# Choice of experts: rank products and one tile's candidate sums on GpSimd

**Trace summary.** The page is one execution under the profiler, slowest core; times in us unless marked ns, Lnnn a source line. Parts: engine busy times, 40 slices in busy tenths (PEclk is TensorE's granted clock), DMA queues, the critical chain, the costliest instruction groups (busy, mean ns, idle before and its releaser), DMA issues. The chain is left out here.

```text
span 3249.7 us, 47037 instructions
## 1 busy us (share of the span) xinstructions
PE 3078.0 (95%) x18562; PEld 2630.4 (81%) x18562; DVE 2111.1 (65%) x2716; ACT 1362.8 (42%) x1496; POOL 5.3 (0%) x8
## 2 busy tenths in 40 slices
PE   8999977899998999999899999999999999999998
PEld 6887876789777888777799878888888888877887
DVE  4656566555677545465479878745886468888744
ACT  4444443444344443345434434444333433334444
POOL 0000000000000000000000000000000000000000
PEclk9999988899999999999999999999999999999999
DMA  6454454145442555444444444455444554444554
GB/s 253 171 191 161 153 174 143 53 163 181 148 166 95 182 181 188 149 155 140 143 160 171 161 147 164 164 191 193 164 166 168 194 186 163 168 155 163 186 194 142
DMA packets 84985, 535.48 MB, mean 165 GB/s; under 512 B 9992, under 2 KB 13696, under 8 KB 28800
## 3 DMA queue, kind: packets, MB, share of 16 engines
q1 hardware_dynamic: 77248, 522.03, 46.0%
q10 hardware_dynamic: 7616, 11.78, 1.1%
HBM read 530.57 MB, written 3.15 MB: 164 GB/s over the span
## 5 line engine op out<-in xcount | busy, mean ns | idle before, releaser
L1946 DVE TENSOR_TENSOR w_lo<-raw,w_hi 128x2048 fp32r<-128x2048 f32 (+2 forms) x500 | 1130.2, 2261 | 960.5 <-ACT w_hi L1323 958.3
L1323 ACT ACTIVATE w_hi<-raw 128x2048 fp32r<-128x2048 f32 (+2 forms) x500 | 945.0, 1890 | 1143.2 <-PE ps L733 421.1
L1163 PE MATMUL ps<-hT,w_hi 128*128 128x512 f32 x1536 | 557.0, 405 | 1.6 <-DVEq L2761 0.8
L731 PE MATMUL ps<-w_hi,hT 128*128 128x512 f32 (+3 forms) x1344 | 523.6, 390 | 12.6 <-DVE w_lo L1946 10.8
L732 PE MATMUL ps<-w_lo,hT 128*128 128x512 f32 (+3 forms) x1344 | 514.6, 383 | 0.0
L733 PE MATMUL ps<-w_hi,hT 128*128 128x512 f32 (+3 forms) x1344 | 514.3, 383 | 0.0
L1165 PE MATMUL ps<-hT,w_lo 128*128 128x256 f32 x1536 | 431.9, 281 | 0.0
L1163 PEld LDWEIGHTS ps<-hT,w_hi 128*128 128x128 f32 x1536 | 289.8, 189 | 72.0 <-issue 1.6
L731 PEld LDWEIGHTS ps<-w_hi,hT 128*128 128x128 f32 x1344 | 254.9, 190 | 61.5 <-issue 15.0
L1201 PE MATMUL ps<-w_hi,c_hi 128*128 128x512 f32 x768 | 299.0, 389 | 3.8 <-DVE c_lo L2804 3.8
L1203 PE MATMUL ps<-w_hi,c_lo 128*128 128x512 f32 x768 | 298.8, 389 | 0.0
(11 more groups left out here) (277 smaller groups left out, 4039.1 us busy)
## 6 DMA issues: line engine op xcount, KB each, us to landing
raw<-in_w_u_t SPq DMA_DIRECT2D x128, 1024.0 KB, 4.7
raw<-in_w_v SPq DMA_DIRECT2D x128, 1024.0 KB, 5.3
raw<-in_w_in_2.0 SPq DMA_DIRECT2D x32, 1024.0 KB, 4.8
raw<-in_odd_w.0 SPq DMA_DIRECT2D x20, 1024.0 KB, 4.7
raw<-in_even_w.0 SPq DMA_DIRECT2D x20, 864.0 KB, 4.4
raw<-in_even_w.3608 SPq DMA_DIRECT2D x16, 1024.0 KB, 4.9
raw<-in_w_out.0 SPq DMA_DIRECT2D x16, 1024.0 KB, 4.8
raw<-in_w_out.1 SPq DMA_DIRECT2D x16, 1024.0 KB, 4.8
```

Of the source, the lines that this page charges most:

```text
L731: pe.matmul(o, hi, wh, start=(j + k == 0), stop=False)
L1163: pe.matmul(ps[:, s % 2, :], wh, hT[:, k].rearrange("p n t -> p (n t)"), start=(k == 0), stop=False, skip_group_check=True)
L1323: act.activation(w_hi[:, s % 2, 0:size], raw[:, s, 0:size], ACT.Copy).then_inc(hi_done, 1)
L1946: dve.tensor_tensor(w_lo[:, s % 2, 0:size], raw[:, s, 0:size], w_hi[:, s % 2, 0:size].bitcast(F32), ALU.subtract).then_inc(lo_done, 1)
```

**Starting point.**

| what | value |
|---|---|
| time, median of 3 runs | 3255.03 us (3254.67 to 3255.51) |
| profiled execution: its time | 3251.46 us |
| its span in the profile | 3249.7 us |
| TensorE busy | 3078.0 us, 95% |
| VectorE busy | 2111.1 us, 65% |
| ScalarE busy | 1362.8 us, 42% |
| GpSimd busy | 5.3 us, 8 instructions |
| granted TensorE clock, mean | 0.979 |

**Reference program.**

```python
def peer_ffn(h, w_pq, sub_keys_1, sub_keys_2, w_u, w_v):
    q = (hf @ w_pq).reshape(T, PEER_HEADS, 2, PEER_HALF)
    s1 = jnp.einsum('thd,kd->thk', q[:, :, 0], sub_keys_1).astype(jnp.float32)
    s2 = jnp.einsum('thd,kd->thk', q[:, :, 1], sub_keys_2).astype(jnp.float32)
    v1, i1 = lax.top_k(s1, PEER_TOPK)
    v2, i2 = lax.top_k(s2, PEER_TOPK)
    cand = (v1[..., :, None] + v2[..., None, :]).reshape(T, PEER_HEADS, PEER_TOPK * PEER_TOPK)
    sc, ci = lax.top_k(cand, PEER_TOPK)
    e1 = jnp.take_along_axis(i1, ci // PEER_TOPK, axis=-1)
    e2 = jnp.take_along_axis(i2, ci % PEER_TOPK, axis=-1)
    experts = e1 * PEER_KEYS + e2
    gates = jax.nn.softmax(sc, axis=-1).astype(h.dtype)
...
    u = jnp.take(w_u, ib, axis=0)
    a = jnp.einsum('td,tkd->tk', hb, u)
    c = gb * jax.nn.gelu(a)
    vv = jnp.take(w_v, ib, axis=0)
    return jnp.einsum('tk,tkd->td', c, vv)
```

**Change tried.** GpSimd does the four multiplications of the lookup, on two buffers `PICK`, and the candidate sums of the second tile, in a buffer of its own. VectorE keeps the comparisons and the adding up, and orders them so that a comparison of a later part stands between a comparison and its adding up. The steps of `choose()` become five fewer: the second tile's sums and four multiplications.

```diff
-    PICK = W(8192, 8, 256)
+    PICK = [W(8192 + 2048 * b, 8, 256) for b in range(2)]
+    CAND_1 = W(22528, 8, 256)
...
     @block.gpsimd
     def _(pool):
+
+        vv = V16[:, 1].rearrange("p (h j) k -> p h j k", j=2)
+        pool.wait_ge(v16_done, 1)
+        pool.tensor_tensor(CAND_1.rearrange("p h (a b) -> p h a b", a=16),
+                           vv[:, :, 0].unsqueeze(3).broadcast_to([P, 8, 16, 16]),
+                           vv[:, :, 1].unsqueeze(2).broadcast_to([P, 8, 16, 16]), ALU.add).then_inc(cand_done, 1)
+        for n in range(4):
+            j, t = n // 2, n % 2
+            ii = I16F[:, t].rearrange("p (h j) k -> p h j k", j=2)[:, :, j]
+            pk = PICK[n % 2].rearrange("p h (a b) -> p h a b", a=16)
+            pool.wait_ge(matched, n + 1)
+            pool.tensor_tensor(pk, pk, ii.unsqueeze(2).broadcast_to([P, 8, 16, 16]), ALU.mult).then_inc(weighed, 1)
...
-            done(dve.tensor_copy(I16F.rearrange("p t c k -> p (t c) k"), I16U))
+            dve.tensor_copy(I16F.rearrange("p t c k -> p (t c) k"), I16U).then_inc(v16_done, 1)
+            dve.wait_ge(v16_done, 1)
...
-                done(dve.tensor_tensor(CAND.rearrange("p h (a b) -> p h a b", a=16),
-                                       vv[:, :, 0].unsqueeze(3).broadcast_to([P, 8, 16, 16]),
-                                       vv[:, :, 1].unsqueeze(2).broadcast_to([P, 8, 16, 16]), ALU.add))
-                yield
+                if t == 0:
+                    done(dve.tensor_tensor(CAND.rearrange("p h (a b) -> p h a b", a=16),
+                                           vv[:, :, 0].unsqueeze(3).broadcast_to([P, 8, 16, 16]),
+                                           vv[:, :, 1].unsqueeze(2).broadcast_to([P, 8, 16, 16]), ALU.add))
+                    yield
+                else:
+                    dve.wait_ge(cand_done, 1)
...
-            for j in range(2):
-                done(dve.tensor_copy(CI16F.rearrange("p t h k -> p (t h) k"), CI16U[:, 1 + j]))
-                for t in range(NT):
-                    ii = I16F[:, t].rearrange("p (h j) k -> p h j k", j=2)[:, :, j]
-                    pk = PICK.rearrange("p h (a b) -> p h a b", a=16)
-                    done(dve.tensor_tensor(pk, CI16F[:, t].unsqueeze(3).broadcast_to([P, 8, 16, 16]),
-                                           IOTA[:, 0:16].unsqueeze(1).unsqueeze(1).broadcast_to([P, 8, 16, 16]),
-                                           ALU.is_equal))
-                    yield
-                    done(dve.tensor_tensor(pk, pk, ii.unsqueeze(2).broadcast_to([P, 8, 16, 16]), ALU.mult))
-                    yield
-                    done(dve.tensor_reduce(hv(KEYS[:, t, j], 8), pk, AX, ALU.add))
-                    yield
+            def match(n):
+                j, t = n // 2, n % 2
+                if t == 0:
+                    done(dve.tensor_copy(CI16F.rearrange("p t h k -> p (t h) k"), CI16U[:, 1 + j]))
+                dve.tensor_tensor(PICK[n % 2].rearrange("p h (a b) -> p h a b", a=16),
+                                  CI16F[:, t].unsqueeze(3).broadcast_to([P, 8, 16, 16]),
+                                  IOTA[:, 0:16].unsqueeze(1).unsqueeze(1).broadcast_to([P, 8, 16, 16]),
+                                  ALU.is_equal).then_inc(matched, 1)
+
+            def add_up(n):
+                dve.wait_ge(weighed, n + 1)
+                done(dve.tensor_reduce(hv(KEYS[:, n % 2, n // 2], 8),
+                                       PICK[n % 2].rearrange("p h (a b) -> p h a b", a=16), AX, ALU.add))
+
+            match(0)
+            yield
+            match(1)
+            yield
+            for n in range(2, 4):
+                add_up(n - 2)
+                yield
+                match(n)
+                yield
+            for n in range(2, 4):
+                add_up(n)
+                yield
```

More of the change, by code:

```diff
@@ L181, in build_in @@
     bank_done = sem("bank_done")
+    v16_done = sem("v16_done")
+    cand_done = sem("cand_done")
+    matched = sem("matched")
+    weighed = sem("weighed")
     c_used = sem("c_used")
@@ L2636, in choose @@
                                            W(OTHER + i * P, P)) for i in range(2)])
-            done(dve.tensor_copy(I16F.rearrange("p t c k -> p (t c) k"), I16U))
+            dve.tensor_copy(I16F.rearrange("p t c k -> p (t c) k"), I16U).then_inc(v16_done, 1)
+            dve.wait_ge(v16_done, 1)
             for t in range(NT):
                 vv = V16[:, t].rearrange("p (h j) k -> p h j k", j=2)
-                done(dve.tensor_tensor(CAND.rearrange("p h (a b) -> p h a b", a=16),
-                                       vv[:, :, 0].unsqueeze(3).broadcast_to([P, 8, 16, 16]),
-                                       vv[:, :, 1].unsqueeze(2).broadcast_to([P, 8, 16, 16]), ALU.add))
-                yield
+                if t == 0:
[5 more added lines that the diff above has]
+                    dve.wait_ge(cand_done, 1)
                 for h in range(0, 8, 2):
-                    yield from top16([(SC16[:, t, h + i], CI16U[:, 0, 8 * t + h + i], CAND[:, h + i],
+                    yield from top16([(SC16[:, t, h + i], CI16U[:, 0, 8 * t + h + i], (CAND, CAND_1)[t][:, h + i],
                                        W(OTHER + i * 2 * P, 2 * P)) for i in range(2)])
```

**Forecast.** VectorE was taken to set the pace where the change acts; a lookup loss of 16 us instead of 7, with the candidates, put the end 8 to 13 us later: 3264 us, 8 in 10 between 3252 and 3271 us.

**After the run.** The kernel needs nearly the same time, 0.29% more.

| | before | after |
|---|---|---|
| time, median of 8 runs each | 3254.03 us (3252.41 to 3255.51) | 3263.41 us (3262.57 to 3264.55) |
| ratio | | 1.0029, 95% interval 1.0018 to 1.0040 |
| span of the profiled execution | 3249.7 us | 3262.3 us |
| first to last start of TensorE's work on the first 32 `w_u` items | 1681.3 to 1880.2: 198.9 us | 1682.2 to 1891.2: 209.0 us |
| VectorE busy | 2111.1 us, 2716 instructions | 2112.0 us, 2711 instructions |

The change makes the kernel slower by 0.29%, 9.4 us. The stage in which the choice is made is 10.1 us longer; this is read from one profiled execution of either kernel, and that of the kernel before, with 3251.46 us, lay 2.6 us under the median of its eight runs. Five VectorE operations of 2.29 us are gone, 11.4 us in all, and still VectorE's busy time is the same: the remaining ones have become longer.

The account below looks back on a forecast made before the run.

Parts of the forecast that it names:

- TensorE's pace of 5.76 us per item is the floor: Lookup: TensorE can't go below 5.76 us per item, so about 2.5 us of 11.4 us comes back, if nothing waits.
- A product takes about 5.2 us: Lookup on GpSimd: one product of 128x2048 takes about 5.2 us, as four of 128x512 took 5.18 us.
- VectorE loses 5.2 us before the first adding up and 2.9 us at each of the three others, some 14 us: Lookup: GpSimd's products and VectorE's two-input operations exclude each other, costing VectorE some 14 us over four adding-up steps.
- About 3 us behind the candidate sums: Behind the second tile's candidate sums on GpSimd: VectorE loses about 3 us.
- Four items take about 39 us instead of 23, and 16 us are lost instead of 7; the end comes 8 to 13 us later: Lookup: four items take 39 us against TensorE's 23; 16 us lost, not 7; with candidates, end 8 to 13 us later.

**Why the prediction was right.**

The forecast was 3264 us, 3252 to 3271, with slower (0.58) likelier than the same time (0.38). Measured were 3263.41 us, 0.29% slower (0.18 to 0.40%). The main cause is shown: while GpSimd multiplies, VectorE's operations with two SBUF inputs stand still. These are the comparisons and the splits (a split is the subtraction that makes `w_lo` of a weight item of 128x2048, once per item). Four of them in the lookup and one behind the candidate sums lost 12.1 us, more than the 11.4 us of work that VectorE was spared. So VectorE's stretch for the choice is hardly shorter (97.7 instead of 101.0 us), with two splits fewer in it, and these two items follow afterwards at TensorE's pace, 5.76 us each. When GpSimd filled a buffer for 5.5 us in place of each product, with the same handovers, the splits and comparisons of the lookup took 2.29 us again, and the kernel 3254.09 us beside 3252.16 us of the kernel before. With copies, which read one input, in place of the fills, they took 3.69 to 3.98 us, and the kernel 3259.3 us in its one execution.

The Trainium skill, "SBUF — State Buffer" (section "Who interferes with whom"), says that a VectorE operation with two SBUF inputs collides with a GpSimd operation that reads SBUF, not with one that only writes, and that the later one stands until the earlier one is over. The traces agree: a comparison of 6.71 us and splits of 4.51 to 4.61 us beside products, 3.69 to 3.98 us beside copies, 2.29 us beside fills.

Point by point:

- *TensorE's pace of 5.76 us per item is the floor, so only about 2.5 us of the 11.4 us could come back.* Right. With the products left out altogether the stage of the 32 items beside the choice was 2.7 us shorter, and the kernel took 3250.04 us beside 3252.16 us. Work taken off VectorE shortens only the items in which VectorE was the slower one, by what it was slower.
- *A product takes about 5.2 us.* Too much: 4.51 to 4.61 us. The forecast added up four operations of a quarter of the size, 5.18 us together. That each carries a fixed cost of its own would explain the difference; no run shows it.
- *VectorE loses 5.2 us before the first adding up and 2.9 us at each of the three others, some 14 us.* The mechanism and the count hold, the size was off: 4.42, 2.22, 2.30 and 2.32 us, 11.3 us in all. And it is not lost before the adding up: all the lost time is in a comparison and in three splits, and the adding up never waited.
- *About 3 us behind the candidate sums.* Too much: one split is 0.88 us longer, and 2.29 us of VectorE's work are gone. With these sums alone on GpSimd the kernel took 3252.59 us beside 3252.16 us. By the records GpSimd's sums ended 1.0 us after the split came up (1751.87 and 1750.85 us). Half a top-16 step, with one-input operations, stands between the sums on VectorE and that split (1748.3 to 1750.85 us). If GpSimd stood until VectorE's own sums ended at 1748.3 us, its sums took about 3.6 us (an estimate from these records), less than a product.
- *Four items take about 39 us instead of 23, and 16 us are lost instead of 7; the end comes 8 to 13 us later.* The sum was too small by its own terms: four items of 6.85 us and 14 us more are 41.4 us, not 39. Four items took 37.3 us (from the split at 1803.70 to that at 1841.03). For the whole choice: from the first split with candidate sums to the one behind the last adding up, 15 items took 101.0 us before (1742.51 to 1843.52); afterwards 13 items took 97.7 us (1743.36 to 1841.03). Two more items at 5.76 us make 109.2 us, 8.2 us more. The stage grew by 10.1 us.
- *Not forecast: the clock.* After 7.35 us without work the granted clock of TensorE stood at 0.50, the lower of its two levels (1.2 GHz), up to 1825 us. That cost nothing at the end, since TensorE then waited 0.89 us for a split again. After a further wait of 3.03 us it fell once more, to 0.87 and 0.79 on the mean of two 5 us stretches, and this item took 7.5 us (1837.87 to 1845.4) instead of 5.76, with VectorE no longer in the way. These 1.7 us and the 8.2 us make 9.9 of the 10.1 us. That share is read from one trace; no run separated it. With fills in place of the products the clock fell too, to 0.86 and 0.80 from 1815 to 1825 us, but there TensorE waited 0.44 us for the next split, so nothing was lost by it.

The nearness of 3264 to 3263.4 us is luck in part. Two sizes were too large, by 4.8 us together (14 for 11.3 us, and 3 for 0.9 us); the sum of the four items was 2.4 us too small and the clock's 1.7 us were missing, 4.1 us together. These nearly cancelled. The direction and the mechanism owe nothing to that.

**What to carry to other kernels.**

Before work goes from VectorE to GpSimd, look at what VectorE does meanwhile: beside operations with two SBUF inputs, a GpSimd operation that reads did not run at the same time here, and at 4.5 us for what VectorE does in 2.29 us the trade lost. Beside the top-16 steps and the adding up, with one input, GpSimd's work cost VectorE nothing here, and where GpSimd only wrote, splits and comparisons kept their 2.29 us; a small conversion was held up all the same (next section). And count first what the stage can give back at all: here the other engine's pace allowed 2 to 3 us of 11.4.

**What the runs showed of the hardware that was not expected.**

- In these traces the engine that waits gets its turn at the end of the other's current operation, even when that engine has the next one ready: the first product, waiting from 1803.86 us, went ahead of the comparison that stood directly behind the split, and that comparison took 6.71 us. The other way round, with only the products on GpSimd, the split of 6.62 us got in between two products that were both ready (13.08 us for the two).
- Lost time of this kind is no wait in the profile: VectorE's and GpSimd's records grow instead (2.29 to 6.71 us, 4.5 to 6.59 us). Compare the longest and shortest of the same operation.
- A conversion of 128x256 with one input (0.28 us) took 1.16 us beside fills (it ended at 1819.04, 0.14 us after the last fill's record at 1818.90) and 2.35 us beside a product, where the adding up of 128x2048, also with one input, kept its 2.27 to 2.29 us. So one input alone is no guarantee. The Trainium skill, "SBUF — State Buffer" (section "Who interferes with whom"), states for a copy or cast that it can use a mode that takes both ports and then collides, and for a reduction that it never does; the numbers agree, though no run tells what mode the conversion used.
- By the records VectorE begins again about 0.14 us before a product's record ends: the split at 1814.84 us would end at 1819.49 if it began with the record's end (1817.20 + 2.29), and ended at 1819.35. VectorE's own records overlap by 0.08 us there (the next begins at 1819.27), so how the records are taken may explain part of it.
